# Seven places instead of four for the inverse parts in the second layer's chunk recurrence

**Profile.** How to read it: one execution, slowest core, us unless ns; L and a number is a source line. 1 busy time by engine, 2 the same in 40 slices (tenths; PEclk the granted TensorE clock), 3 DMA queues, 4 the chain that set the end, 5 groups by cost and what they waited for, 6 DMA issues and landing times.

```text
span 1907.1 us, 43023 instructions
## 1 busy us (share of the span) xinstructions
PE 1761.4 (92%) x18617; PEld 1668.8 (88%) x18617; DVE 982.5 (52%) x1407; ACT 722.4 (38%) x953; POOL 218.0 (11%) x307
## 2 busy tenths in 40 slices
PE   7999879799999999997999888878899999999997
PEld 6999877699999999997888777865599999999997
DVE  4476774644433444446788545533644442444444
ACT  4353353355521222333566223223445531222243
POOL 1042551000000000020060112112100000000000
PEclk8999988899999999998999968777899999999999
DMA  4322141332232223330222300010143232223321
GB/s 130 89 67 54 49 107 47 84 111 84 87 106 67 85 85 101 85 104 23 79 67 67 80 4 4 4 36 13 33 106 114 87 107 78 67 88 101 88 67 58
DMA packets 234669, 138.95 MB, mean 73 GB/s; under 512 B 4720, under 2 KB 229360, under 8 KB 234528
## 3 DMA queue, kind: packets, MB, share of 16 engines
q1 hardware_dynamic: 226784, 116.73, 21.4%
q0 software_dynamic: 4864, 15.90, 3.3%
q10 hardware_dynamic: 2880, 4.21, 0.6%
HBM read 128.66 MB, written 8.16 MB: 72 GB/s over the span
## 4 chain that ended last, share of the span: by engine, by line
PE 80%; DVE 8%; ACT 5%; issue 4%; POOL 2%; DMA 1%; ACTq 0%; SPq 0%; DVEq 0%; POOLq 0%
PE ps L351 62%; PE ps L1881 2%; PE ps L2505 1%; PE ps L1628 1%; DVE w_rest L320 1%; ACT w_head L315 1%; PE ps L1862 1%; PE ps L2473 1%; PE ps L1169 1%; POOL mix L984 1%; PE ps L1093 1%; PE ps L2462 1%; PE ps L2801 1%; PE ps L1900 1%; POOL mix L985 0%
## 5 line engine op out<-in xcount | busy, mean ns | idle before, releaser
L351 PE MATMUL ps<-x_split,w_head 128*128 128x272 f32 (+1 forms) x5312 | 897.5, 291 | 25.7 <-DVE x_split L1418 8.5
L351 PEld LDWEIGHTS ps<-x_split,w_head 128*128 128x128 f32 x5312 | 761.3, 191 | 39.9 <-issue 27.4
L351 PE MATMUL ps<-x_split,w_rest 128*128 128x272 f32 (+1 forms) x2656 | 554.2, 290 | 0.0
L315 ACT ACTIVATE w_head<-w_raw 128x1024 fp32r<-128x1024 f32 (+1 forms) x205 | 227.1, 1108 | 580.8 <-PE ps L351 564.3
L351 PEld LDWEIGHTS ps<-x_split,w_rest 128*128 128x128 f32 x2656 | 419.9, 191 | 0.0
L320 DVE TENSOR_TENSOR w_rest<-w_raw,w_head 128x1024 fp32r<-128x1024 f32 (+1 forms) x205 | 268.2, 1308 | 173.2 <-ACT w_head L315 173.1
L351 PE MATMUL ps<-hidden_split,w_head 128*128 128x272 f32 x1408 | 233.2, 287 | 0.0
L351 PEld LDWEIGHTS ps<-hidden_split,w_head 128*128 128x128 f32 x1408 | 198.0, 188 | 0.0
L351 PE MATMUL ps<-hidden_split,w_rest 128*128 128x272 f32 x704 | 145.3, 287 | 0.0
L1459 DVE TENSOR_TENSOR hT<-hT,ps 128x544 f32<-128x544 f32 (+1 forms) x40 | 28.8, 721 | 161.2 <-PE ps L351 161.2
L351 PEld LDWEIGHTS ps<-hidden_split,w_rest 128*128 128x128 f32 x704 | 110.1, 188 | 0.0
(11 more groups left out here) (454 smaller groups left out, 2147.0 us busy)
## 6 DMA issues: line engine op xcount, KB each, us to landing
w_raw<-in_w_ffn_gate SPq DMA_DIRECT2D x44, 512.0 KB, 3.8
w_raw<-in_w_ffn_up SPq DMA_DIRECT2D x44, 512.0 KB, 3.8
w_raw<-in_w_ffn_down SPq DMA_DIRECT2D x32, 704.0 KB, 4.6
w_raw<-in_w_in_even SPq DMA_DIRECT2D x29, 512.0 KB, 3.9
w_raw<-in_w_ple_gate SPq DMA_DIRECT2D x16, 512.0 KB, 4.1
w_raw<-in_w_out_even SPq DMA_DIRECT2D x8, 512.0 KB, 4.0
w_raw<-in_rw_wr SPq DMA_DIRECT2D x8, 512.0 KB, 4.0
w_raw<-in_rw_wk SPq DMA_DIRECT2D x8, 512.0 KB, 4.0
```

The costliest lines, as they stand in the source:

```text
L315: act.activation(wh[:, s, 0:kt * P], raw[:, s, 0:kt * P], ACT.Copy).then_inc(head_ok[s], 1)
L351: mm = pe.matmul(ps[:, 2 * s + h, 0:half.stop - half.start], w[:, s, k * P:(k + 1) * P], x[:, k, half], start=first and k == 0, stop=k == ...
```

**Old kernel.**

| what | value |
|---|---|
| time, median of 3 runs | 1906.39 us (1905.3 to 1907.33) |
| profiled execution: time, span | 1908.84 us, 1907.1 us |
| TensorE busy | 1761.4 us (92%) |
| VectorE, ScalarE, GpSimd busy | 982.5, 722.4, 218.0 us |
| chain that ended last | TensorE 80%, VectorE 8%, ScalarE 5%, issue 4% |
| 1160 to 1180 us: TensorE busy, granted clock | 17.09 us of 20, 0.83 |
| 1180 to 1200 us: TensorE busy, granted clock | 16.48 us of 20, 0.75 |

**Reference program.**

```python
def step(s, inp):
    r_t, lw_t, k_t, v_t, kk_t, a_t = inp
    s_kk = jnp.einsum('bhik,bhk->bhi', s, kk_t)
    s = (s * jnp.exp(lw_t)[:, :, None, :]
         - s_kk[..., :, None] * (kk_t * a_t)[..., None, :]
         + v_t[..., :, None] * k_t[..., None, :])
    return s, jnp.einsum('bhij,bhj->bhi', s, r_t)
```

**Patch.** The four places of a chunk become seven. Before, eleven of the fifteen parts stood together in place 2, between U and the output product. Now U is followed by X5 and P2, the output product by P6 and X2, the state product by X6 and P3, and A, X3, O, P4, vt, kt stand behind them; aT and P5 stand apart, on either side of oR. All products and copies stay, only their order on each engine changes. kt comes directly behind vt, where the output and state products stood between them.

```diff
--- before.py
+++ after.py
@@ -2412,13 +2412,13 @@
 
         def in_chunk(streams, n, slot):
 
-            order = ("o", "on", "ononononono", "o")[slot]
+            order = ("o", "n", "o", "on", "on", "on", "ononoo")[slot]
             for who in order:
                 if who == "o" and n + 1 in streams:
                     next(streams[n + 1], None)
                 if who == "n" and n + 2 in streams:
                     next(streams[n + 2], None)
-            if slot == 3:
+            if slot == 6:
                 for _ in streams.get(n + 1, ()):
                     pass
 
@@ -2776,12 +2776,14 @@
                     mm = pe.matmul(ps[half(1 - p ^ c), 2 + c, i * NC:(i + 1) * NC], qrF[half(c), 2 * i + p, 0, tokens],
                                    hst[half(c), 2 * i + p, :], start=False, stop=True, skip_group_check=True)
                 mm.then_inc(*O2.pe.done(f"R{n}"))
+            go_on(1)
+            if n > 0:
                 pe.wait_ge(*O2.act.at(f"o{n - 1}"))
                 for i, p, c in tile_heads:
                     mm = pe.matmul(ps[half(c ^ p), 4 + p, 256 + i * CP:256 + (i + 1) * CP], hst[half(c), 2 * i + p, :],
                                    qrF[half(c), 2 * i + p, 1, tokens], start=i == 0, stop=False, skip_group_check=True)
                 mm.then_inc(*O2.pe.done(f"oR{n}"))
-            go_on(1)
+            go_on(2)
             pe.wait_ge(*O2.act.at(f"R{n}"))
             pe.wait_ge(*O2.act.at(f"X{n}_{LEVELSP}"))
             for i, p, c in tile_heads:
@@ -2789,7 +2791,7 @@
                 mm = pe.matmul(ps[half(1 - p), 2 + g, 256 + i * NC:256 + (i + 1) * NC], xT[half(o), head_cols(c, i)],
                                rb[half(o), 256 * c + i * NC:256 * c + (i + 1) * NC], start=True, stop=True)
             mm.then_inc(*O2.pe.done(f"U{n}"))
-            go_on(2)
+            go_on(3)
             pe.wait_ge(*O2.act.at(f"U{n}"))
             pe.wait_ge(*O2.dve.at(f"U{n}"))
             pe.wait_ge(*O2.dve.at(f"O{n}_0"))
@@ -2801,12 +2803,14 @@
                 pe.matmul(ps[half(g), 4 + p, 256 + i * CP:256 + (i + 1) * CP], vu[:, i, p, g, :],
                           sO[:, 512 * c + (2 * i + p) * CP:512 * c + (2 * i + p + 1) * CP], start=n == 0 and i == 0, stop=True,
                           skip_group_check=True)
+            go_on(4)
             for i, p, c in tile_heads:
                 at = P * n + 64 * c
                 mm = pe.matmul(ps[half(c), 4 + p, i * NC:(i + 1) * NC], rows_p[:, 2 * i + p, at:at + 64], vu[:, i, p, c ^ p, :],
                                start=False, stop=True, skip_group_check=True)
             mm.then_inc(*O2.pe.done(f"o{n}"))
-            go_on(3)
+            go_on(5)
+            go_on(6)
 
         def pe_sample_chunk(pe):
             n = SAMPLE
@@ -2883,10 +2893,10 @@
             by4 = hst.rearrange("p (s i) v -> p s i v", s=2)
             dve.tensor_tensor(by4, by4, wc[:, :, :, NCP + n:NCP + n + 1].to_broadcast([P, 2, 4, NC]), ALU.mult).then_inc(
                 *O2.dve.done(f"H{n}"))
-            go_on(3)
+            go_on(6)
 
         def pool_chunk(pool, n, go_on):
-            for slot in range(4):
+            for slot in range(7):
                 go_on(slot)
 
         vux2 = [quad[:, 2048 + 512 * k:2560 + 512 * k] for k in range(4)]
```

**Effect.** Run time stayed within half a per cent, up by 0.40%.

The changed kernel takes 1912.64 us (median, 1907.72 to 1917.5) against 1904.54 us of the kernel before in the same comparison: ratio 1.0040, 95% interval 1.0029 to 1.0052. It is slower by 0.4%.

The account below looks back on a forecast made before the run. TensorE was taken to bound the recurrence, with code delivery close behind: 19.9 of 20.4 us a chunk. About 0.5 us a chunk over eight chunks (3 to 4 us) plus perhaps 1 us at loaded states gave 1902.3 us, range 1889 to 1908.

Parts of the forecast that it names:

- the new wait of kt: In each chunk, kt's wait for the copies of vt was to fall into time in which code arrives.
- a bound: Per chunk of the recurrence: 5.1 code packets at 3.91 us, 19.9 us, which no order of parts goes under.
- code delivery: TensorE's stops named issue, 3.91 us apart, were read as waits for 16 KB code packets, about 128 matmuls each.
- the spreading: Idle time between chained products: about 2 us a chunk could go, only about 0.5 under the code limit.
- The other side: TensorE stalls more evenly, stays at the lower clock, loses about 0.7 us a chunk: 1912 us; slower given 0.12.
- The loaded states: Last prompt chunk: output and state products between two waits for loaded states (5.1 us), worth perhaps 1 us.

**Why the prediction was wrong.**

The forecast was 1902.3 us, a gain of about 4 us, with 1889 to 1908 as its range. The kernel takes 1912.64 us, 0.4% more than before.

**Main cause.** The output and state products no longer stand between the transposes vt and kt. kt writes the banks that vt's copies still read, so it now waits for them in every chunk: 7.0 us in seven chunks, where the kernel before has none. With the state product put back between vt and kt, and everything else of the change kept, the kernel took 0.9994 of the time before (0.9978 to 1.0011). With kt moved behind vt in the kernel before, and nothing else changed, it took 1.0074 (1.0057 to 1.0091). A second part of the same move: VectorE's sum and scaling of the state, 1.37 us, come ahead of the mask of A, and O waits for it, 4.8 us in five chunks. Putting the state product back removed this wait too. With only VectorE's work on the state and ScalarE's copy of the output moved back, the median was 1909.53 us and the ratio 1.0038 (1.0017 to 1.0060): a loss stays while kt's wait stays, and how much of it is O's isn't settled.

**The step that failed.** The prediction saw the new wait of kt and put it at nothing, since it "falls into time in which code arrives"; it measured 7.0 us. Behind that stood a bound: 5.1 packets of code a chunk, at 3.91 us each, 19.9 us, under which no order of the parts could go. The 3.91 us came from the dense part of a chunk and were applied to the whole of it, as if code went on arriving while TensorE stood. The traces show that it didn't. In the changed kernel no packet of code began between 1173.24 and 1179.72 us, and the one at 1179.72 began 1.69 us after that wait had ended; the 126 matmuls with the wait among them took 6.56 us (1175.57 to 1182.13), and the last 1.49 us of that were a stop for this packet. In the kernel with P5 and aT exchanged the same happened: 5.84 us with a kt wait of 1.04 among them, the next packet 1.20 us after the wait, and at the end a stop of 0.82 us. In five stretches (two in the changed kernel, one in the kernel with P5 and aT exchanged, two in the one with VectorE's work on the state and ScalarE's output copy moved back) kt's wait came soon after a stop for code, and each time the next packet began only 1.2 to 1.7 us after the wait. There the wait puts off the code itself. Why a packet isn't asked for earlier, no run tried.

A floor on a chunk would in any case not make a new wait free while chunks lie above it: the four chunks that the prediction averaged to 20.4 us took 21.47, 19.61, 21.31 and 19.30 us, and the changed kernel's whole chunks took 19.93 to 26.72.

**What held: code delivery.** The stops named issue are TensorE waiting for the next packet of code. All 16 of them in the seven chunks of the changed kernel lie whole multiples of 256 instructions apart, to within one instruction. In the seven chunks of the kernel before, the changed kernel and four of the five variants, each such stop ended 1.2 to 1.6 us after a packet had landed. With 256 instructions more on TensorE's queue the page counted one packet more (117 for 116), and the stops moved by exactly the added instructions. The Trainium skill, Runtime: NRT & Kernel Launch, section "Instruction fetch mechanics", has code refilled in blocks of 16 KiB, 256 instructions; the trace agrees (1.90 MB in 116 packets, one more for 256). The Trainium skill, in the same section, also calls the crossing of such a block mostly hidden; here it isn't, with stops of up to 1.93 us. (The 652 matmuls of a chunk are what the trace records. In the source it is 332: each of the 320 block products is recorded twice, the 12 transposes of vt and kt once.)

**What held: little to gain from the spreading.** The prediction gave it 0.5 us a chunk. With the state product put back between vt and kt, the spread order comes out level with the old one, 0.9994 within 0.17%: its waits for other engines fell by 3.5 us and the issue time rose by 5.2. In none of these traces did two neighbouring whole chunks take less than twice 19.9 us together, though single chunks of the kernel before took 19.30 and 19.61; whether that is a floor for other orders, no run shows. Exchanging P5 and aT, which took X5's wait of 4.2 us away, gained nothing either (1.0051 of before, against 1.0040); why stays open, since the stops for issue fell too, and the profiled run had a lower clock.

**The other side.** The prediction named 1912 us as its strongest way to be wrong, through a lower clock. The time came true by luck and the mechanism didn't: in the profiled runs the granted clock over the seven chunks rose from 0.78 to 0.87 and TensorE's busy time fell by 8.7 us. Idle time rose by 14.0 us, 7.7 in waits for other engines and 6.2 under issue.

**The loaded states.** The prediction gave 1 us for the output and state products between these waits. From the av product of the last prompt chunk to the first product of the sample chunk it was 21.2 us instead of 24.0, but the five products of the sample chunk then ran slower (about 1.08 us for 32 matmuls, before mostly 0.65) and took back 2.2 us.

**What to carry to other kernels.**

When work is spread out to fill one wait, look at what it stood between before: list the pairs (a product, the copy that frees its bank or makes its input, the next product) that the moved work had kept apart, and price each as a wait. A bound from one scarce supply doesn't make other waits free: ask, stretch by stretch, whether the supply is late there anyway, and whether the wait comes before the next piece of it is asked for and so puts that off too. And moving a product moves the other engines' work on it: here a state sum on VectorE came ahead of a mask that TensorE needed sooner.

**What the runs showed of the hardware.**

A wait for a mark long reached isn't free on TensorE's queue: 32 recorded instructions of this kind behind av opened gaps of 2.7 to 3.1 us, some 90 ns each. In the two chunks in which av itself ran at the full clock (0.69 us for the group) and the clock then fell, the groups after the gap were about 0.85 us apart instead of 0.5 for some 3 us; in the other six chunks the clock was low already before the gap.

TensorE stopped at every 256th instruction where it ran dense 32-matmul groups at full clock (0.49 us a group): one packet in 3.3 to 4.3 us, although the DMA engines were otherwise nearly idle (a share of 0.02 to 0.04). At that pace the 256 instructions of four such groups take 2 us; of the 3.63 to 3.88 us between the stops of one chunk of the changed kernel, 0.96 to 1.44 were the stop. The times of the packets, from the same traces without the one with the added waits: behind a stop for code the next packet began to move 1.0 to 1.9 us after TensorE had gone on, or 3.1 to 4.1 us where kt's wait came soon after the stop; a packet took 0.9 to 1.7 us, and where TensorE stopped for it, TensorE went on 1.2 to 1.6 us after the landing.
